# Delta rule: turned late columns as products with the identity, keys times state in level 5, late columns and two turned copies on VectorE

## The chip, the core and the metric

The kernel runs on one core of a Trainium2 chip. Its engines are TensorE (PE; PEld is its weight load), VectorE (DVE), ScalarE (ACT), GpSimd (POOL) and SyncE (SP), which issues transfers. Each engine runs its own instructions in order and waits on semaphores for the others. The metric is the device time of one execution, in microseconds (us).

## What is computed

One layer of an encoder over 2048 tokens: an input projection, a gated delta rule in both directions (4 heads of 128), attention, an output projection and a mixture of experts. The change touches the delta rule alone. In the reference, per head and chunk of tokens:

```python
lower = jnp.where(strict, jnp.einsum('bhncd,bhnsd->bhncs', k_beta, k) * decay, 0.0)
sol = lax.linalg.triangular_solve(eye + lower, rhs, left_side=True, lower=True, unit_diagonal=True)
u, w = sol[..., :DV], sol[..., DV:]
def step(state, xs):
    v_new = u_i - jnp.einsum('bhcd,bhde->bhce', w_i, state)
    o_i = jnp.einsum('bhcd,bhde->bhce', qd_i, state) + jnp.einsum('bhcs,bhse->bhce', a_i, v_new)
    state = state * d_i[..., None, None] + jnp.einsum('bhcd,bhce->bhde', kt_i, v_new)
```

The kernel uses chunks of 128 tokens. It inverts the unit triangular matrix by doubling, applies the inverse to (values less keys times state), and carries the state from chunk to chunk. The backward direction does the same over the reversed sequence.

## The kernel before

`gated_delta` runs 16 rounds (`chunk(i, j)` on each engine); in round t the forward direction (index 0, names ending in f) handles chunk t and the backward one (index 1, b) chunk 15-t, four heads each. Per direction there are four PSUM banks a to d (`bank_fa` ... `bank_bd`, in TensorE's code A, B, C, D).

The inverse T is built in levels n = 1 to 6 (`LEVELS` is 7), each joining blocks of 2^n rows to blocks twice as large. A level n up to 5 is a ring of steps:

- TensorE: Y = M·T into bank a, where M is the masked matrix of level n (`m_t`; for the packed levels 3 to 5 `m_t_packed`, L1133, which computes only the half of the rows that change, f in partitions 0 to 63 and b in 64 to 127, by turns);
- TensorE: T turned (transposed) into bank c (`t_turned`). In packed levels only the late column blocks of T are turned: ScalarE gathers them into `T_late` first (L957), which for b is 128 columns wide with zeros in half of them, and TensorE turns f's four heads and then b's (L1153);
- ScalarE copies Y_f, U_f, Y_b, U_b out of PSUM in this order (L965, L971);
- TensorE: the product with U and Y into bank b (`t_m_t_packed`, L1169; L1160 in levels 1 and 2), here called T·M·T;
- VectorE subtracts the change from T, f then b (L1054). The next level starts when both are done.

Level 6 works on halves: T is turned whole (L1155), `m_t_last` (L1142) writes bank a, ScalarE copies Y_last and U, TensorE computes keys times state into bank a (L1218) and then the last turning product into bank c (L1179). VectorE subtracts keys times state from the values (`v_less_known`, L1057, here the rest subtraction) and U's half (L1060). Then TensorE computes v_new (L1223), VectorE scales it (L1072), and TensorE computes output and state change (L1230 to L1233). VectorE updates the state (L1079).

Between the levels each engine also does the work for the next round, at places fixed by the order of the code: `sums` (L1108), `keys_keys` (L1113, after levels 3 and 4) and `keys_queries` (L1117, after levels 5 and 6) on TensorE; `differences` (L1007), `lower` (L1019 to L1029, after levels 4 and 5), `attend` (L1033) and `first_level` (L1037) on VectorE; `exponents` on ScalarE. GpSimd's `prepare` (L915 to L922) scales keys, queries and decays of the next round in eight operations as soon as its data have landed, and after `lower` makes the 14 masked matrices M (L936). What sets the order everywhere is the code of each engine; there is no scheduler.

Of the kernel before, what the change touches and what calls it, by code (L numbers as in the profile page):

```python
# [10 lines left out]
ACT = mybir.ActivationFunctionType  # L11
# [659 lines left out]
def gated_delta(nc, top, dr, gates):  # L671
# [14 lines left out]
    with ExitStack() as ctx:  # L686
# [139 lines left out]
        T_late = [sb(f"T_late_{d}", [P, H, width]) for d, width in (("f", P // 2), ("b", P))]  # L826
# [40 lines left out]
        PACK = slice(0, P // 2)  # L867
        EARLY = [slice(0, P // 2), slice(P // 2, P)]
# [9 lines left out]
        with nc.Block() as block:  # L878
# [64 lines left out]
            def _(act):  # L943
# [7 lines left out]
                def chunk(i, j, last=False):  # L951
                    t = i * 2 + j
                    for n in range(1, LEVELS):
                        if packed(n):
                            for d in range(2):
                                act.wait_ge(*t_ready[d].now(t, n - 1))
                                act.activation(T_late[d][:, :, OWN[d]].rearrange("p h (m b) -> p h m b", b=1 << n), T_blocks(T[d][j][:, :, :], n, 1 - d), ACT.Copy).then_inc(late_ready[d].sem, 1)  # L957
                        for d in range(2):
# [5 lines left out]
                            elif packed(n):  # L964
                                act.activation(Y[d][OWN[d], :, PACK], banks[d][0][OWN[d], :, PACK], ACT.Copy).then_inc(y_copied[d].sem, 1)  # L965
                            else:
                                act.activation(some_blocks(Y[d][:, :, :], n, d), some_blocks(banks[d][0][:, :, :], n, d), ACT.Copy).then_inc(y_copied[d].sem, 1)
                            if n > 1:
                                act.wait_ge(*u_pe[d].now(t, n - 1))
                                own_rows = OWN[d] if packed(n) else slice(0, P)  # L970
                                act.activation(U[d][own_rows, :, :], banks[d][2][own_rows, :, :], ACT.Copy).then_inc(u_copied[d].sem, 1)  # L971
# [13 lines left out]
            def _(dve):  # L985
                own = Chain(dve, own_dve, 2 * 2 * (H + 3 * (H - 1)))
                for d in range(2):
                    dve.memset(S[d][:, :, :], 0.0)
                    if d:
                        dve.memset(T_late[d][:, :, OWN[1 - d]], 0.0)  # L990
# [48 lines left out]
                def chunk(i, j, last=False):  # L1039
# [4 lines left out]
                    for n in range(1, LEVELS):  # L1044
                        for d in range(2):
# [9 lines left out]
                            else:  # L1055
                                dve.wait_ge(*known_pe[d].now(t))
                                dve.tensor_tensor(rest[d][:, :, :], v_tok[:, j, d], banks[d][0][:, :, :], ALU.subtract).then_inc(rest_ready[d].sem, 1)  # L1057
                                dve.wait_ge(*umu_pe[d].now(t))
                                half = lambda x: x[EARLY[d], :, LATE[d]]
                                dve.tensor_tensor(half(U[d]), half(U[d]), half(banks[d][2]), ALU.subtract).then_inc(u_last[d].sem, 1)  # L1060
                        if not last:
# [32 lines left out]
            def _(pe):  # L1094
# [42 lines left out]
                def m_t_last(j):  # L1137

                    for h in range(H):
# [6 lines left out]
                def t_turned(t, j, n, d):  # L1146

                    pe.wait_ge(*(late_ready[d].now(t, n - FIRST_PACKED + 1) if packed(n) else t_ready[d].now(t, n - 1)))
                    if n > 2:
                        pe.wait_ge(*u_copied[d].now(t, n - 2))  # L1150
                    if packed(n):
                        pe.sem_inc(passed, 1)
                        each_head(lambda h: pe.transpose(C[d][0:OWN[d].stop, h, :], T_late[d][:, h, :], ident[:, :])).then_inc(u_pe[d].sem, 1)  # L1153
                    else:
                        each_head(lambda h: pe.transpose(C[d][:, h, :], T[d][j][:, h, :], ident[:, :])).then_inc(u_pe[d].sem, 1)  # L1155
# [17 lines left out]
                def t_m_t_turned():  # L1173


# [7 lines left out]
                def chunk(i, j, last=False):  # L1183
                    t = i * 2 + j
                    nxt = following(i, j)
                    for n in range(1, LEVELS):

                        if packed(n):
                            m_t_packed(t, j, n)
                        for d in range(2):  # L1190
# [7 lines left out]
                            if n > 1:  # L1198
                                t_turned(t, j, n, d)
                        if n == LEVELS - 1:  # L1200
                            m_t_last(j)
# [12 lines left out]
                    for d in range(2):  # L1214
                        pe.wait_ge(*grown[d].now(t))
                        pe.wait_ge(*y_copied[d].now(t))
# [1402 lines left out]
```

## Time and profile before

| | us |
|---|---|
| median of 3 runs | 3414.82 (3414.48 to 3419.74) |
| profiled execution | 3413.58 |
| its span | 3412.0 |
| mean granted TensorE clock | 0.944 |

Over the span TensorE is busy 2974.9 us (87%), VectorE 2369.2 (69%), ScalarE 1915.8 (56%), GpSimd 539.2 (16%). The delta-rule stage lies between about 680 and 1330 us, a fifth of the span. Matmul passes in single precision appear as two records each, turnings as one. A row of a timeline has start, duration, engine, line, operation, output<-inputs, shapes, count, and in brackets the idle time before it with what ended it. In a table of windows each engine has its busy time and, in brackets, its instructions; the granted clock is a share of 2.4 GHz.

### The profile page before, as it was taken

To read this page: it belongs to the slowest core of one execution; us is meant where nothing else is said; L and a number is where in the kernel's file an instruction comes from. 1 tells how busy PE (TensorE), PEld (TensorE's weight loads), DVE (VectorE), ACT (ScalarE), POOL (GpSimd) and SP (SyncE) were. 2 spreads that over 40 slices of the span, in tenths; PEclk is the share of its full clock that TensorE was granted. 3 is DMA by queue.
4 is the path that set the end of the run, shared out by engine and by line. 5 is a ranking of instruction groups with operands and counts; after the bars stand their busy time and mean duration, and the time that the engine had idled before them with its cause. 6 is when DMAs were issued, how large, how long until landed. Compare 5 with 4: busy or idle time off the path is not lost. (4 is left out here: it accounts for less than half of the span.)

```text
span 3412.0 us, 51271 instructions
## 1 busy us (share of the span) xinstructions
PE 2974.9 (87%) x16920; PEld 2416.2 (71%) x16920; DVE 2369.2 (69%) x2857; ACT 1915.8 (56%) x2444; POOL 539.2 (16%) x582
## 2 busy tenths in 40 slices
PE   7996999578888886999999998999099999999990
PEld 5774887468887785677777775787078888888870
DVE  4554655455555554888888886554379998999977
ACT  4443454234344443788878877222078887888862
POOL 0110000065555550000000000000411101111103
PEclk9998999789999997999999999999599999999995
DMA  4324122221221113000000001544377799977947
GB/s 147 110 104 145 50 71 93 63 80 62 65 88 62 61 62 106 16 13 19 15 18 18 18 6 49 190 175 147 106 272 252 269 352 397 364 249 290 363 179 308
DMA packets 278484, 465.38 MB, mean 136 GB/s; under 512 B 57205, under 2 KB 131957, under 8 KB 277386
## 3 DMA queue, kind: packets, MB, share of 16 engines
q1 hardware_dynamic: 252186, 378.91, 32.1%
q0 software_dynamic: 19456, 60.87, 5.0%
q10 hardware_dynamic: 6768, 24.64, 1.8%
q8 instruction: 43, 0.70, 0.1%
q14 instruction: 31, 0.25, 0.0%
HBM read 357.40 MB, written 107.00 MB: 136 GB/s over the span
## 5 line engine op out<-in xcount | busy, mean ns | idle before, releaser
L1539 DVE TENSOR_TENSOR probs_rest<-probs,probs_first 128x1024 fp32r<-128x1024 f32 x256 | 313.4, 1224 | 83.8 <-ACT probs_first L1595 82.8
L1589 ACT ACTIVATE probs<-scores_by_key 128x1024 f32<-128x1024 f32 x256 | 262.9, 1027 | 139.8 <-PE scores_by_key L1440 139.7
L1525 DVE TENSOR_REDUCE row_max<-scores_by_query 128x1 f32<-128x1024 f32 x251 | 306.2, 1220 | 24.4 <-PE scores_by_query L1452 23.3
L1595 ACT ACTIVATE probs_first<-probs 128x1024 fp32r<-128x1024 f32 x256 | 271.5, 1060 | 8.2
L2316 DVE TENSOR_TENSOR w_piece_rest<-w_up_slots,w_piece_first 128x2048 fp32r<-128x2048 f32 x94 | 215.5, 2293 | 53.6 <-ACT w_piece_first L2237 53.6
L2237 ACT ACTIVATE w_piece_first<-w_gate_slots 128x2048 fp32r x94 | 180.9, 1924 | 125.3 <-issue 73.0
L2316 DVE TENSOR_TENSOR w_piece_rest<-w_down_slots,w_piece_first 128x2048 fp32r<-128x2048 f32 x94 | 215.1, 2289 | 19.9 <-ACT w_piece_first L2237 18.3
L2316 DVE TENSOR_TENSOR w_piece_rest<-w_gate_slots,w_piece_first 128x2048 fp32r<-128x2048 f32 x94 | 215.5, 2292 | 18.1 <-ACT w_piece_first L2237 15.5
L1462 PE MATMUL pv<-probs_first,v_first 128*65 128x512 f32 x512 | 205.6, 402 | 0.7 <-DVE probs_rest L1539 0.7
L2057 POOL DMA_INDIRECT scratch_slot_token<-token_ids,dest x32 | 32.3, 1010 | 1095.5 <-DVE dest L1998 1082.6
L1464 PE MATMUL pv<-probs_rest,v_first 128*65 128x512 f32 x512 | 202.2, 395 | 0.0
L1463 PE MATMUL pv<-probs_first,v_rest 128*64 128x512 f32 x512 | 201.4, 393 | 0.0
L2237 ACT ACTIVATE w_piece_first<-w_down_slots 128x2048 fp32r x92 | 176.8, 1922 | 34.8 <-PE up_psum L2379 34.3
L1054 DVE TENSOR_TENSOR T_f<-T_f,bank_fb 128x256 f32<-128x256 f32 x80 | 33.7, 421 | 211.5 <-PE bank_fb L1169 155.8
L2237 ACT ACTIVATE w_piece_first<-w_up_slots 128x2048 fp32r x94 | 180.0, 1915 | 0.0
L490 PE MATMUL proj_b<-x_first,w_first 128*128 128x512 f32 x384 | 155.3, 404 | 15.7 <-DVE x_rest L615 15.7
L1452 PE MATMUL scores_by_query<-k_first,q_parts 128*128 128x512 f32 x502 | 161.0, 402 | 5.5 <-DVE row_max L1525 4.2
L1435 PE MATMUL scores_by_key<-q_parts,k_first 128*128 128x512 f32 x512 | 163.0, 399 | 0.0
L1440 PE MATMUL scores_by_key<-q_shift,k_rest 65*128 65x512 f32 x512 | 162.2, 398 | 0.2 <-ACT q_shift L1604 0.2
L2379 PE MATMUL gate_psum<-w_piece_first,rows_T_first 128*128 128x512 f32 x376 | 152.7, 406 | 2.7 <-DVE rows_T_rest L2320 2.7
L2379 PE MATMUL down<-w_piece_first,hidden_T_first 128*128 128x512 f32 x376 | 151.9, 404 | 2.7 <-ACT y_block L2258 2.7
L490 PE MATMUL proj_b<-x_first,w_rest 128*128 128x512 f32 x384 | 151.2, 394 | 0.0
(464 smaller groups left out, 8100.8 us busy)
## 6 DMA issues: line engine op xcount, KB each, us to landing
w_gate_slots<-in_w_gate SPq DMA_DIRECT2D x32, 2048.0 KB, 12.9
w_up_slots<-in_w_up SPq DMA_DIRECT2D x32, 2048.0 KB, 15.8
w_down_slots<-in_w_down SPq DMA_DIRECT2D x32, 2048.0 KB, 9.7
scratch_y<-y_block ACTq DMA_DIRECT2D x47, 512.0 KB, 6.4
scratch_y<-zeros_g SPq DMA_DIRECT2D x17, 512.0 KB, 4.9
x_in<-in_x SPq DMA_DIRECT2D x16, 512.0 KB, 4.0
scratch_xT<-xT_tile POOLq DMA_DIRECT2D x16, 512.0 KB, 4.5
scratch_feat<-features SPq DMA_DIRECT2D x8, 1024.0 KB, 4.2
```

Of the source, the lines that this page charges most:

```text
L490: ins = pe.matmul(out, w[:, b % 2, k, :], x[:, k, c * 512:(c + 1) * 512], start=k == 0 and x is x_first and w is w_first, stop=k == KD - 1 ...
L1435: pe.matmul(st[:, s % S_RING, x, :], k_first[:, un.g, keys], flat(q_parts[:, un.j, group(un.g), :]), start=True, stop=False)
L1462: pe.matmul(out, v_first[:, kt, un.g, :], first, start=kt == 0, stop=False)
L1463: pe.matmul(out[0:ATT_D, :], v_rest[:, kt, un.g, :], first, start=False, stop=False)
L1464: ins = pe.matmul(out, v_first[:, kt, un.g, :], rest, start=False, stop=kt == TILES - 1)
L1525: dve.tensor_reduce(peak[:, un.g, x // 2, x % 2:x % 2 + 1], flat(sweep_place(x % room)[:, :, :]), AX.X, ALU.max).then_inc(peaked.sem, 1)
L1539: dve.tensor_tensor(at_slot(p_rest), at_slot(prob), at_slot(p_first).bitcast(F32), ALU.subtract).then_inc(rest_ready.sem, 1)
L1589: act.activation(pair_of(prob[:, s % P_RING, :, :]), pair_of(st[:, s % S_RING, :, :]), ACT.Exp, scale=SCALE).then_inc(exped.sem, 1)
L1595: act.activation(pair_of(p_first[:, s % P_RING, :, :]), pair_of(prob[:, s % P_RING, :, :]), ACT.Copy).then_inc(first_ready.sem, 1)
L2237: act.activation(w_first[:, place(b, j, x), :], src, ACT.Copy).then_inc(w_rounded, 1)
L2316: dve.tensor_tensor(w_rest[:, at_place, :], src, w_first[:, at_place, :].bitcast(F32), ALU.subtract).then_inc(ready.sem, 1)
L2379: ins = pe.matmul(out, x, w[:, at_place, cols:cols + 512], start=start and n == 0, stop=stop and n == 2)
```

## The change

1. In the packed levels the late columns are turned by products with the identity as the moving operand, f and b by turns, each into its own half of the partitions (`t_turned_packed`). `T_late` is 64 columns wide for both directions, with no zeros.
2. The late columns for level n+1 are gathered by VectorE right after the subtractions of level n, ahead of `differences` and `lower`.
3. ScalarE copies Y_f, Y_b and then U in packed levels; in levels 3 and 4 U_f is copied by VectorE instead.
4. Keys times state moves from behind level 6 to level 5, between the turning and T·M·T, as soon as Y is out of bank a; the two rest subtractions move behind VectorE's subtractions of level 5, ahead of `lower` of b; `m_t_last` now waits for both of them, since it writes bank a.

```diff
+        turned_by_vector = lambda n, d: d == 0 and n < LEVELS - 2
@@ ScalarE, chunk, packed levels
-                            for d in range(2):
-                                act.wait_ge(*t_ready[d].now(t, n - 1))
-                                act.activation(T_late[d][:, :, OWN[d]]..., T_blocks(T[d][j][:, :, :], n, 1 - d), ACT.Copy).then_inc(late_ready[d].sem, 1)
+                                act.wait_ge(*y_pe[d].now(t, n))
+                                act.activation(Y[d][OWN[d], :, PACK], banks[d][0][OWN[d], :, PACK], ACT.Copy).then_inc(y_copied[d].sem, 1)
+                            for d in range(2):
+                                if turned_by_vector(n, d):
+                                    continue
+                                act.wait_ge(*u_pe[d].now(t, n - 1))
+                                act.activation(U[d][OWN[d], :, :], banks[d][2][OWN[d], :, :], ACT.Copy).then_inc(u_copied[d].sem, 1)
@@ VectorE, chunk
+                        if packed(n) and turned_by_vector(n, 0):
+                            dve.wait_ge(*u_pe[0].now(t, n - 1))
+                            dve.tensor_copy(U[0][OWN[0], :, :], banks[0][2][OWN[0], :, :]).then_inc(u_copied[0].sem, 1)
...
+                        if packed(n + 1):
+                            for d in range(2):
+                                dve.wait_ge(*t_ready[d].now(t, n))
+                                dve.tensor_copy(T_late[d]..., T_blocks(T[d][j][:, :, :], n + 1, 1 - d)).then_inc(late_ready[d].sem, 1)
+                        if n == LEVELS - 2:
+                            for d in range(2):
+                                dve.wait_ge(*known_pe[d].now(t))
+                                dve.tensor_tensor(rest[d][:, :, :], v_tok[:, j, d], banks[d][0][:, :, :], ALU.subtract).then_inc(rest_ready[d].sem, 1)
@@ TensorE
+                def m_t_last(t, j):
+                    for d in range(2):
+                        pe.wait_ge(*rest_ready[d].now(t))
...
-                        each_head(lambda h: pe.transpose(C[d][0:OWN[d].stop, h, :], T_late[d][:, h, :], ident[:, :])).then_inc(u_pe[d].sem, 1)
+                def t_turned_packed(t, n):
+                    for d in range(2):
+                        pe.wait_ge(*u_copied[d].now(t, n - 2))
+                        pe.wait_ge(*late_ready[d].now(t, n - FIRST_PACKED + 1))
+                    for h in range(H):
+                        for d in range(2):
+                            ins = mm(C[d][OWN[d], h, :], T_late[d][:, h, :], ident[:, :], start=True, stop=True)
+                def keys_state(t, j):
+                    for d in range(2):
+                        pe.wait_ge(*grown[d].now(t))
+                        pe.wait_ge(*y_copied[d].now(t, LEVELS - 2))
+                        each_head(lambda h: mm(A[d][:, h, :], kg[d][j][:, h, :], S[d][:, h, :], start=True, stop=True)).then_inc(known_pe[d].sem, 1)
```

VectorE between the subtractions of level 3 and those of level 4 (T with 32 columns x 8 and 16 x 16 blocks), before:

```order
L1054 TENSOR_TENSOR T_f<-T_f,bank_fb 128x32x8
L1054 TENSOR_TENSOR T_b<-T_b,bank_bb 128x32x8
L1048 REGISTER_ALU
L1054 TENSOR_TENSOR T_f<-T_f,bank_fb 128x16x16
L1054 TENSOR_TENSOR T_b<-T_b,bank_bb 128x16x16
```

and after the change:

```order
L1059 TENSOR_TENSOR T_f<-T_f,bank_fb 128x32x8
L1059 TENSOR_TENSOR T_b<-T_b,bank_bb 128x32x8
L1067 COPY T_late_f<-T_f 128x256
L1067 COPY T_late_b<-T_b 128x256
L1049 COPY U_f<-bank_fc 64x512
L1053 REGISTER_ALU
L1059 TENSOR_TENSOR T_f<-T_f,bank_fb 128x16x16
L1059 TENSOR_TENSOR T_b<-T_b,bank_bb 128x16x16
```

The two late copies and the copy of U_f have come between them from ScalarE.

TensorE in level 5, from the turning of the late columns to the first of the T·M·T products, before:

```order
L1153 MATMUL bank_fc<-ident_c,T_late_f 64x128 x4
L1153 MATMUL bank_bc<-ident_c,T_late_b 128x128 x4
L1165 REGISTER_ALU
L1169 MATMUL bank_fb<-Y_f,U_f 128x64
L1169 MATMUL bank_bb<-Y_b,U_b 128x64
```

and after, from the last pair of turning products:

```order
L1175 MATMUL bank_fc<-ident_c,T_late_f 64x128
L1175 MATMUL bank_bc<-ident_c,T_late_b 64x128
L1181 ISA
L1182 REGISTER_ALU
L1183 MATMUL bank_fa<-state_f,k_grown_f 128x128 x4
L1183 MATMUL bank_ba<-state_b,k_grown_b 128x128 x4
L1197 MATMUL bank_fb<-Y_f,U_f 128x64
L1197 MATMUL bank_bb<-Y_b,U_b 128x64
```

Keys times state of both directions (eight products) now stands between them.

VectorE from the subtractions of level 5 to U's last subtraction, before:

```order
L1054 TENSOR_TENSOR T_f<-T_f,bank_fb 128x8x32
L1054 TENSOR_TENSOR T_b<-T_b,bank_bb 128x8x32
L1019 SCALAR_TENSOR_TENSOR T_b<-bank_bd,scalars,level_masks 128x128 x4
L1023 SCALAR_TENSOR_TENSOR L_T_b<-bank_bd,scalars,decay_b 128x128 x4
L1028 REGISTER_ALU
L1029 TENSOR_TENSOR T_b<-T_b,ident_c 128x512
L1032 REGISTER_ALU
L1033 TENSOR_TENSOR attn_T_f<-bank_fd,decay_f 128x512
L1057 TENSOR_TENSOR v_less_known_f<-v_tokens,bank_fa 128x512
L1060 TENSOR_TENSOR U_f<-U_f,bank_fc 64x4x64
L1057 TENSOR_TENSOR v_less_known_b<-v_tokens,bank_ba 128x512
L1060 TENSOR_TENSOR U_b<-U_b,bank_bc 64x4x64
```

and after:

```order
L1059 TENSOR_TENSOR T_f<-T_f,bank_fb 128x8x32
L1059 TENSOR_TENSOR T_b<-T_b,bank_bb 128x8x32
L1071 TENSOR_TENSOR v_less_known_f<-v_tokens,bank_fa 128x512
L1071 TENSOR_TENSOR v_less_known_b<-v_tokens,bank_ba 128x512
L1021 SCALAR_TENSOR_TENSOR T_b<-bank_bd,scalars,level_masks 128x128 x4
L1025 SCALAR_TENSOR_TENSOR L_T_b<-bank_bd,scalars,decay_b 128x128 x4
L1030 REGISTER_ALU
L1031 TENSOR_TENSOR T_b<-T_b,ident_c 128x512
L1034 REGISTER_ALU
L1035 TENSOR_TENSOR attn_T_f<-bank_fd,decay_f 128x512
L1063 TENSOR_TENSOR U_f<-U_f,bank_fc 64x4x64
L1063 TENSOR_TENSOR U_b<-U_b,bank_bc 64x4x64
```

The two rest subtractions have moved ahead of `lower` of b.

## Rows read from the trace of the kernel before

**Rows 1.** Windows by stage: us, busy of PE, PEld, DVE, ACT, POOL, clock, DMA, GB/s

```profile
708.00:1287.00 579.00, 505.30 (x5198) 464.93 (x5197) 319.98 (x867) 243.53 (x511) 320.84 (x337) 0.98 0.20 65
...
1287.00:1328.00 41.00, 31.84 (x287) 28.65 (x285) 9.59 (x24) 12.91 (x28) 0.00 (x0) 0.79 0.04 14
```

**Rows 2.** Table of waits, 708 to 1287: us in total, times, longest

```profile
PE bank_fb L1169 <- ACT U_b L971: 52.5, 45, 1.2
```

**Rows 3.** Timeline, VectorE, one round: start, us, engine, line, operation

```profile
989.98 0.42 DVE L1054 TENSOR_TENSOR T_f<-T_f,bank_fb 128x256 f32<-128x256 f32 x1 [3.12 <-PE bank_fb L1169]
...
995.01 0.42 DVE L1054 TENSOR_TENSOR T_f<-T_f,bank_fb 128x256 f32<-128x256 f32 x1 [4.28 <-PE bank_fb L1169]
...
1000.03 0.42 DVE L1054 TENSOR_TENSOR T_f<-T_f,bank_fb 128x256 f32<-128x256 f32 x1 [1.61 <-PE bank_fb L1169]
...
1001.74 1.12 DVE L1023 SCALAR_TENSOR_TENSOR L_T_b<-bank_bd,scalars,decay_b 128x128 f32<-128x128 f32 x4
...
1006.50 0.41 DVE L1060 TENSOR_TENSOR U_f<-U_f,bank_fc 64x256 f32<-64x256 f32 x1 [0.81 <-PE bank_fc L1179]
...
1008.60 0.68 DVE L1072 TENSOR_TENSOR v_new_f<-bank_fb,scalars 128x512 f32<-128x512 f32 x1
```

**Rows 4.** Timeline, TensorE, level 4 (rows x1: first of 16 passes)

```profile
991.00 0.27 PE L1133 MATMUL bank_fa<-T_f,M_T_f 128*64 128x64 f32 x1
...
991.61 0.63 PE L1153 MATMUL bank_fc<-ident_c,T_late_f 128*64 128x128 f32 x4
...
992.07 0.60 PE L1153 MATMUL bank_bc<-ident_c,T_late_b 128*128 128x128 f32 x4
...
993.90 0.29 PE L1169 MATMUL bank_fb<-Y_f,U_f 64*128 64x64 f32 x1 [1.22 <-ACT U_b L971]
```

**Rows 5.** Timeline, ScalarE, level 4

```profile
990.76 0.42 ACT L957 ACTIVATE T_late_b<-T_b 128x256 f32<-128x256 f32 x1
...
993.17 0.58 ACT L971 ACTIVATE U_b<-bank_bc 64x512 f32<-64x512 f32 x1
```

**Rows 6.** Timeline, TensorE, level 6 and after (1005.78: first of 16)

```profile
1002.91 1.16 PE L1117 MATMUL bank_bd<-q_channels,k_channels 128*128 128x128 f32 x8 [0.30 <-DVE L_T_b L1023]
...
1003.90 1.06 PE L1218 MATMUL bank_fa<-state_f,k_grown_f 128*128 128x128 f32 x8
...
1005.78 0.27 PE L1179 MATMUL bank_fc<-U_f,Y_last_f 64*64 64x64 f32 x1
...
1006.96 1.16 PE L1223 MATMUL bank_fb<-v_less_known_f,U_f 128*128 128x128 f32 x8 [0.50 <-DVE U_f L1060]
...
1009.33 0.49 PE L1230 MATMUL bank_fd<-state_f,q_grown_f 128*128 128x128 f32 x2 [0.16 <-DVE v_new_f L1072]
```

**Rows 7.** Timeline, VectorE, copies within SBUF in the first round

```profile
705.46 0.74 DVE L999 CAST pick_chunk<-pick_in 96x128 fp32r x1
...
706.12 0.17 DVE L1000 COPY scalars<-gate_table 128x28 f32 x1
...
706.88 0.71 DVE L1000 COPY scalars<-gate_table 128x28 f32 x1
```

**Rows 8.** Timeline, GpSimd, beside level 4

```profile
990.94 1.29 POOL L919 TENSOR_TENSOR decay_b<-decay_b,upto 128x512 f32<-128x512 f32 x1
...
993.40 1.28 POOL L922 TENSOR_TENSOR q_grown_b<-q_channels,grow_b 128x512 f32<-128x512 f32 x1
```

**Rows 9.** Timeline, VectorE, first_level in two rounds

```profile
738.69 1.32 DVE L1037 TENSOR_TENSOR U_f<-ident_c,M_T_f 128x512 f32<-128x512 f32 x1
...
739.93 1.21 DVE L1037 TENSOR_TENSOR U_b<-ident_c,M_T_b 128x512 f32<-128x512 f32 x1
...
1009.82 3.38 DVE L1037 TENSOR_TENSOR U_f<-ident_c,M_T_f 128x512 f32<-128x512 f32 x1
```

**Rows 10.** Timeline, VectorE, first subtraction of two successive rounds

```profile
784.76 0.42 DVE L1054 TENSOR_TENSOR T_f<-T_f,bank_fb 128x256 f32<-128x256 f32 x1 [1.15 <-PE bank_fb L1160]
...
824.01 0.42 DVE L1054 TENSOR_TENSOR T_f<-T_f,bank_fb 128x256 f32<-128x256 f32 x1 [1.13 <-PE bank_fb L1160]
```

More of the change, by code:

```diff
@@ L825, in gated_delta @@
         Y, Y_last = big("Y"), big("Y_last")
-        T_late = [sb(f"T_late_{d}", [P, H, width]) for d, width in (("f", P // 2), ("b", P))]
+        T_late = [sb(f"T_late_{d}", [P, H, P // 2]) for d in ("f", "b")]
         late_ready, passed = ct("late_ready", PACKED), sem("c_passed")
@@ L955, in chunk @@
                             for d in range(2):
-                                act.wait_ge(*t_ready[d].now(t, n - 1))
-                                act.activation(T_late[d][:, :, OWN[d]].rearrange("p h (m b) -> p h m b", b=1 << n), T_blocks(T[d][j][:, :, :], n, 1 - d), ACT.Copy).then_inc(late_ready[d].sem, 1)
-                        for d in range(2):
+                                act.wait_ge(*y_pe[d].now(t, n))
[5 more added lines that the diff above has]
+                                act.activation(U[d][OWN[d], :, :], banks[d][2][OWN[d], :, :], ACT.Copy).then_inc(u_copied[d].sem, 1)
+                        for d in range(0 if packed(n) else 2):
                             act.wait_ge(*y_pe[d].now(t, n))
@@ L1135, in m_t_packed @@
                                 ins.then_inc(y_pe[d].sem, 1)
-                def m_t_last(j):
+                def m_t_last(t, j):
+                    for d in range(2):
+                        pe.wait_ge(*rest_ready[d].now(t))
+                    pe.sem_inc(passed, 1)
                     for h in range(H):
@@ L1171, in t_m_t_packed, with t_m_t_turned @@
                                 ins.then_inc(tmt_pe[d].sem, 1)
-                def t_m_t_turned():
+                def t_m_t_turned(t):
+                    for d in range(2):
+                        pe.wait_ge(*y_copied[d].now(t))
+                        pe.wait_ge(*u_copied[d].now(t))
+                    pe.sem_inc(passed, 1)
                     for h in range(H):
@@ L1197, in chunk @@
                                 pe.wait_ge(*state_ready[d].last(i, j))
-                            if n > 1:
+                            if n > 1 and not packed(n):
                                 t_turned(t, j, n, d)
+                        if n == LEVELS - 2:
+                            keys_state(t, j)
                         if n == LEVELS - 1:
-                            m_t_last(j)
+                            m_t_last(t, j)
                         elif packed(n):
@@ L1213, in chunk @@
                                 keys_queries(*nxt, n - 5)
-                    for d in range(2):
-                        pe.wait_ge(*grown[d].now(t))
-                        pe.wait_ge(*y_copied[d].now(t))
-                        pe.wait_ge(*u_copied[d].now(t))
-                        each_head(lambda h: mm(A[d][:, h, :], kg[d][j][:, h, :], S[d][:, h, :], start=True, stop=True)).then_inc(known_pe[d].sem, 1)
-                    t_m_t_turned()
+                    t_m_t_turned(t)
                     for d in range(2):
```

21 lines of the change are left out of this document (8 added, 13 removed).

## The prediction

> **What bounds the kernel now.** I read the windows by stage first, then the table of waits of the delta-rule stage, then one round of it in order of time on each engine. The stage holds 16 rounds; 15 of them, from the first round's first T_f subtraction to the last round's, fill 579 us, in which TensorE is busy 87% (505.3), VectorE 55%, ScalarE 42%, GpSimd 55% [rows 1]. In the levels TensorE is not short of work but of inputs: the longest wait that ends at it is the product T·M·T (L1169) waiting for ScalarE's copy of U_b, 52.5 us in 45 waits [rows 2]. That is three waits in each of 15 rounds, one per packed level (3, 4, 5).
>
> One round serves as the example. Its level 4 opens at S = 989.98, the start of VectorE's subtraction T_f of level 3, and ends 5.03 us later at 995.01; level 5 takes 5.02, to 1000.03 [rows 3]. Inside: M·T starts at S+1.02 (991.00), the turning of f at S+1.63 (991.61), that of b ends at 992.67, and T·M·T starts at 993.90 [rows 4]. Between lie ScalarE's copies Y_f, U_f, Y_b and U_b in that order, the last ending at 993.75 [rows 5]. So a level is a closed ring over four engines, and what ends last in it is ScalarE's queue. The late copies T_late lie on ScalarE until 991.18 and are over before TensorE can turn them at 991.61 [rows 4, 5].
>
> Level 6 runs from 1000.03 to 1009.33, when the output products begin. Its ring is: T_b and L_T_b by VectorE until 1002.86 [rows 3]; keys-queries product of b 1002.91, keys times state from 1003.90 to 1005.78 (1.88), then the last turning product, U_f subtraction at 1006.50, products for v_new 1006.96, and the output products at 1009.33 [rows 3, 6]. From there TensorE is busy without a gap until the next round.
>
> **The change part by part**, in us of a round, at full clock.
>
> *Level 3 and level 4, copies.* U_f goes to VectorE, beside U_b on ScalarE, and U_b no longer queues behind U_f. Turnings of f and b by turns end together: 16 passes of 64 columns of output, f and b on different halves. M·T is such a pair of halves and issues 16 passes in 0.61 (991.00 to 991.61), so a pair of 64 moving columns costs under 0.08 [rows 4]; with 128 moving columns, the passes of keys times state cost 1.88/16 = 0.12 each [rows 6]. If halves run side by side, eight pairs take 0.94 and a tail, and end where the two turnings end now (S+2.69). If they did not, it would be 1.88, 0.9 more in each of three levels; I take the first, since M·T has the same two halves. Then ScalarE's U_b (0.58) ends at S+3.29 and VectorE's copy of 512 columns from PSUM (0.68, as v_new) at S+3.39 [rows 3, 5], and T·M·T starts some 0.13 later at S+3.54 in place of S+3.92: **−0.38** in level 3, **−0.38** in level 4. In level 3 VectorE's other work (T_late copies, four decay operations) ends before the turned bank is there, so the copy does not queue.
>
> *The late columns on VectorE.* Six copies of 256 columns, SBUF to SBUF. Without a wait each is between 0.17 (a copy of 28 columns) and 0.42 (a subtraction of 256): I take 0.27, between the two and nearer to the copy, since a subtraction reads two operands [rows 3, 7]. They stand behind the two subtractions, so they start at S+0.72 and, unhindered, end at S+1.25, before the M·T product leaves TensorE at S+1.63: nothing. That cover is 0.38 wide. But GpSimd runs at this time, back to back: q_grown_f until decay_b starts at 990.94, then decay_b, k_grown_b and q_grown_b to 994.68 [rows 8]. The trace has copies of this kind beside GpSimd: CAST of 128 columns took 0.74 and COPY of 28 columns 0.71 at 705.46 and 706.88 with GpSimd's masks running; the COPY at 706.12, directly behind such a CAST, took 0.17 [rows 7]. And VectorE's subtractions of two SBUF tiles in first_level took 1.32 and 1.21 in place of 0.68: each waited for one whole GpSimd instruction, in 12 rounds of 15 [rows 9]. So a copy waits until GpSimd's instruction ends. In level 4 the wait r of the first is, from the GpSimd starts of fourteen rounds, 0.06 to 1.12, mean 0.59 (0.62 in the round shown: 990.32 to 990.94). Then GpSimd's next instruction goes ahead (1.23), and the second copy after it. T_late is there at S + 0.72 + 0.59 + 0.27 + 1.23 + 0.27 + 0.05 = S+3.13, against the cover's S+1.63: **+1.50** in level 4. Level 3's copies fall between k_tail_f and k_tail_b, level 5's behind GpSimd's last instruction: 0 there.
>
> The page "SBUF — State Buffer" of the Trainium skill (Who interferes with whom) says that a 2-port VectorE operation, which an fp32 SBUF-to-SBUF copy can be, and a GpSimd instruction exclude each other for a whole instruction, and that a VectorE operation with one SBUF input in the ordinary mode never contends. By its second half the copies would cost 0 here if they ran in the ordinary mode (0.42 each); the 0.71 COPY speaks for the first.
>
> *Keys times state in level 5.* It comes behind the turning product on TensorE, which is free from S+2.57. The gap until T·M·T (S+3.92) is 1.35 wide, the two products are 1.88 long [rows 4, 6]; level 5 has U_f and U_b on ScalarE still, so nothing else gets faster. T·M·T then starts near S+4.42: **+0.50**.
>
> *Level 6, from S6 = 1000.03.* Removed from TensorE's chain: 1.88. Added on VectorE ahead of lower(b): two rest subtractions, 1.22 (0.61 apart, as two such 512-column operations in a row are); lower(b) ends at S6+4.05 in place of 2.83 [rows 3]. The new wait of m_t_last for both rests ends near S6+2.0, where it started at 1.9: the keys-queries product behind it waits for lower(b) anyhow. Keys-queries b 4.10, last turning 5.09 (0.99 later, as 1002.91 to 1003.90), U_f subtraction 5.81, v_new products 6.27 and 7.33, output products 8.27. Now it is 9.30: **−1.03**. Cover: attend(f) ends at 5.25, before the U_f subtraction; ScalarE's copies end by 4.5, before 5.09.
>
> Sum with a successor round: −0.38 − 0.38 + 1.50 + 0.50 − 1.03 = +0.21; times 15 = +3.2. The last round has no GpSimd work and runs at a mean granted clock of 0.79 [rows 1]; its parts give −1.3, to which I add nothing. Against the profiled execution (3413.58, span 3412.0) this is +1.9, so 3415.5; the median of the three runs is 1.24 above the profiled one, so I forecast **3416.7**. A measurement of this kernel can tell about 0.2%, 6.8 us, from no change.
>
> **Rivals.**
> (a) *Both late copies slip through one gap of GpSimd*, as the 0.17 COPY did [rows 7]. Then T_late is ready at S+0.72+r+0.52, past the cover by 0.29 on average: round −1.00, sum −16.3, 3398.5. Against it: U_f and U_b of first_level never did [rows 9].
> (b) *The copies don't meet GpSimd at all* (ordinary mode). Round −1.29, sum −20.7, 3394.
> (c) *The copy is passed over until GpSimd has nothing left.* U_f took 3.38 in 3 of 15 rounds, through four GpSimd instructions [rows 9]. In level 4 GpSimd goes on to 994.68, so T_late comes at 995.2, and the level pays 3.95 in place of 1.50: +2.45 a round. This turns the result **slower**: from 3 such rounds of 15 it is +7, beyond what can be told from no change with the forecast's 2; in half of them 3436, in all 3453. For it: GpSimd is back to back here too. Against: the three cases all began within 0.04 of a GpSimd start, and so did the other twelve.
> (d) *The clock.* Six of the 15 rounds last 39.0 to 39.3 (784.76 to 824.01 is 39.25) in place of 38.2, 6.0 in all, and the stage's mean granted clock is 0.98, the last round's 0.79 [rows 1, 10]: TensorE was at 1.2 GHz for a part of them and at 2.4 GHz in the round shown. The change puts real products where turnings stood, which fills the same time. If the clock then stays at 2.4 GHz, −6 and some −2 in the last round: 3408.7 with the forecast's rest. TensorE's stall in level 4 works the other way, so I take 0. The page "TensorE: Matmul & The Clock Gate" (Part 4: PE-mode transpose) says that transposes do not count as busy for the clock gate the way products do; by it (d) would come true.
>
> **How the numbers follow.** Forecast 0.35 (3409 to 3425: two rounds with r near 0 may miss a gap at 1.2 each, a few may fall to (c)); (a) 0.18; (b) 0.13, with (d) down to 3388; (d) alone 0.12; (c) in half the rounds or more 0.12; products not side by side 0.04 (3 x 0.9 x 16 = +43); something else 0.06. Most below 3390 and above 3440 is left out: range 3390 to 3440. Faster than 3408: (a), (b), half of (d) and tails, 0.44. Within: 0.27. Slower than 3421.6: (c), halves not side by side, the forecast's upper tail, 0.29.
>
> **What would show it.** Right: the T_late copies of level 4 take 0.9 and 1.5 in the mean, T·M·T of level 4 waiting for TensorE's turning and this for VectorE; level 4 lasts 6.2 in place of 5.03 and level 5 5.5 in place of 5.02; S6 to the output products takes 8.3. Wrong: both copies at 0.3 (b), only the first long (a), single copies of 3 to 5 us (c), all rounds of equal length (d). If VectorE is late with U_f in level 3 or 4, the term −0.38 fails; if the level 6 ring does not shorten, ScalarE or TensorE holds it there and not lower(b).

## The result and the profile after

The changed kernel takes **3451.57 us** (median of 4 runs, 3443.15 to 3458.57), the kernel before, beside it, 3414.65. The ratio is 1.0106, 95% interval 1.0079 to 1.0134: 37 us **slower**, clear of noise though it is only 1.1%, and above the forecast range. The profiled execution took 3454.47 us, its span 3452.7, at a mean granted clock of 0.941. The line numbers of this section are those of the changed kernel: L1059 subtraction of a level, L1067 late copies, L1049 copy of U_f on VectorE, L1175 turning products, L1183 keys times state, L1197 T·M·T, L1134 and L1188 the two products of levels 1 and 2, L1261 the state change.

The fifteen rounds lie between 713.37 and 1334.88: 621.5 us where they took 578.5 (708.39 to 1286.90). So the stage alone explains the loss: +43.0. The windows of the changed kernel (columns as in [rows 1]) show that its rounds are not alike: the whole, then round 1, round 7 and round 13, counted from 0:

```profile
713.37:1334.88 621.51, 517.96 (x5553) 477.74 (x5553) 385.20 (x986) 197.28 (x390) 326.36 (x336) 0.96 0.20 62
756.02:801.66 45.64, 37.40 (x372) 34.43 (x371) 25.74 (x67) 13.15 (x26) 21.37 (x22) 0.89 0.27 83
1007.88:1052.86 44.98, 36.48 (x372) 33.48 (x371) 25.39 (x67) 13.16 (x26) 21.36 (x22) 0.92 0.25 80
1258.04:1296.33 38.29, 33.01 (x373) 30.62 (x372) 25.07 (x67) 13.15 (x26) 21.42 (x22) 1.00 0.23 71
```

Round 13 is what I had priced: 38.29, where an undisturbed round before with the same place near the loop's end (14) took 38.23 and my sum said 38.44. The others are not. The six rounds 1, 3, 5, 7, 9 and 11 take 41.8 to 45.6, the even ones up to 42.7. The code of a pass through the loop holds two rounds, so each of these six odd rounds ends where TensorE branches back. The table of waits of the stage (what waits, for what, us in total, times, longest) shows what is there:

```profile
PE bank_fc L1175 <- DVE T_late_b L1067: 24.4, 21, 1.9
PE bank_fb L1197 <- DVE U_f L1049: 23.6, 30, 0.8
PE bank_bd L1128 <- DVE L_T_b L1025: 20.1, 15, 1.3
PE bank_fa L1134 <- issue: 10.9, 6, 2.1
PE bank_fb L1188 <- issue: 8.2, 6, 2.1
```

Three of these follow from what I had named: the turnings wait for T_late_b, T·M·T waits 23.6 us for U_f in place of U_b's 52.5 [rows 2], and the keys-queries product of b waits for `lower` of b, which now stands behind the rest subtractions. The two with "issue" are new: six times each, 19.1 us, TensorE waited for nothing that other engines did. At the end of round 5 they read, on TensorE's timeline:

```profile
958.29 1.06 PE L1261 MATMUL bank_bc<-v_new_b,k_tail_b 128*128 128x128 f32 x8
960.93 1.15 PE L1134 MATMUL bank_fa<-T_f,M_T_f 128*128 128x128 f32 x8 [1.58 <-issue]
...
964.78 1.05 PE L1188 MATMUL bank_fb<-Y_f,U_f 128*128 128x128 f32 x8 [1.80 <-issue]
```

And the queue that carries TensorE's instructions is busy in the stage (queue, kind: packets, MB, share). Before, from 708 to 1287 us:

```profile
q8 instruction: 9, 0.15, 0.1%
```

After, from 713 to 1335 us:

```profile
q8 instruction: 64, 1.05, 0.7%
```

Before, none of its packets falls between 773 and 1253 us: the loop's code stays in the engine. After, nine packets of 16 KB come in every pass, for example at 956, 958, 963, 969, 979, 997, 1011, 1018 and 1035 us, and again from 1043 on. The first three of them fit the two idle times: the second packet starts at 958.28 and takes 1.03, and TensorE goes on at 960.93; the third starts at 962.52 and takes 0.96, and TensorE goes on at 964.78. Per round TensorE has 24 matmuls and 24 weight loads more (5553 against 5193 of each in 15 rounds): a turning is one pass, a product in single precision two.

**VectorE against GpSimd** behaved as forecast. Round 13, VectorE:

```profile
1264.22 0.29 DVE L1067 COPY T_late_f<-T_f 128x256 f32<-128x256 f32 x1
1264.42 0.29 DVE L1067 COPY T_late_b<-T_b 128x256 f32<-128x256 f32 x1
...
1268.62 0.78 DVE L1067 COPY T_late_f<-T_f 128x256 f32<-128x256 f32 x1
1269.33 1.38 DVE L1067 COPY T_late_b<-T_b 128x256 f32<-128x256 f32 x1
```

GpSimd in the same round:

```profile
1267.96 1.29 POOL L923 TENSOR_TENSOR k_grown_f<-k_channels,grow_f 128x512 f32<-128x512 f32 x1
1269.19 1.37 POOL L924 TENSOR_TENSOR q_grown_f<-q_channels,grow_f 128x512 f32<-128x512 f32 x1
1270.49 1.34 POOL L921 TENSOR_TENSOR decay_b<-decay_b,upto 128x512 f32<-128x512 f32 x1
```

and TensorE behind them:

```profile
1270.96 0.29 PE L1175 MATMUL bank_fc<-ident_c,T_late_f 128*64 128x128 f32 x1 [1.30 <-DVE T_late_b L1067]
```

Free, a copy takes 0.29. In level 4 the first waits for the end of k_grown_f (some 0.5), the second for the whole of q_grown_f (0.29 + 1.09). In the even rounds, however, level 3's second copy is caught too. Round 12, VectorE:

```profile
1225.31 0.30 DVE L1067 COPY T_late_f<-T_f 128x256 f32<-128x256 f32 x1
1225.53 1.38 DVE L1067 COPY T_late_b<-T_b 128x256 f32<-128x256 f32 x1
```

GpSimd:

```profile
1222.70 1.04 POOL L917 TENSOR_TENSOR k_tail_b<-k_tokens,scalars 128x512 f32<-128x512 f32 x1 [2.04 <-DMA v_tokens<-scratch_tok]
1224.18 1.27 POOL L921 TENSOR_TENSOR decay_f<-decay_f,upto 128x512 f32<-128x512 f32 x1 [0.45 <-ACT decay_f L949]
1225.42 1.34 POOL L923 TENSOR_TENSOR k_grown_f<-k_channels,grow_f 128x512 f32<-128x512 f32 x1
```

In round 13 GpSimd waits for the data of k_tail_b until 1265.74, in round 12 they come 4 us earlier, measured from the level's start (1262.74 and 1223.83), so its row of four back-to-back operations begins in level 3. This is so in rounds 0, 2, 4, 6, 8, 10 and 12, at +1.2 in level 3 (6.41 against 5.21) where nothing else disturbs it. In five of them the first copy of level 4 then takes only 0.28 or 0.29, and in four of these level 4 lasts 5.5 to 5.7 in place of 6.0.

Against fifteen rounds like round 13 (574.4) the stage is 47.2 longer. The ends of the six odd rounds, 3.5 to 4.2 longer than those of the even ones, make 22.9 of it, level 3 12.7, level 5 9.9 and level 4 2.9 (1.2 too much in all, as round 13's own end is 0.07 longer than most). Level 5 had one late copy of 1.10, in round 11, and all others at 0.29 or less; but for that one its share goes with the granted clock, which lies under 1.00 in seven rounds and as low as 0.88.

### The profile page after: what moved, and what is told of

Same layout as the page of the kernel before. It is cut to its first block and busy times, and to the rows that moved or that the text cites. A ratio compares the mean times of both kernels' runs of the same rounds, so it can differ in the third digit from the quotient of the medians.

```text
span 3452.7 us, 52072 instructions
## 1 busy us (share of the span) xinstructions
PE 2988.0 (87%) x17304; PEld 2431.0 (70%) x17304; DVE 2437.2 (71%) x2984; ACT 1866.5 (54%) x2316; POOL 545.2 (16%) x582
## 5 line engine op out<-in xcount | busy, mean ns | idle before, releaser
L490 PE MATMUL proj_b<-x_rest,w_first 128*128 128x512 f32 x384 | 152.2, 396 | 0.0
## 6 DMA issues: line engine op xcount, KB each, us to landing
w_gate_slots<-in_w_gate SPq DMA_DIRECT2D x32, 2048.0 KB, 12.7
```

The source lines that it names most:

```text
L490: ins = pe.matmul(out, w[:, b % 2, k, :], x[:, k, c * 512:(c + 1) * 512], start=k == 0 and x is x_first and w is w_first, stop=k == KD - 1 ...
```

## The experiments

The two suspects were, first, TensorE's longer program and, second, the late copies on VectorE. The first four runs shared 19 runs of the kernel before (median 3414.26), the next four 7 (3415.13), the last three 25 (3413.39).

**Longer program alone.** The kernel before, with its work unchanged:

```diff
                         elif packed(n):
+                            for _ in range(20):
+                                pe.sem_inc(passed, 1)
                             t_m_t_packed(t, n)
```

> The kernel before with 20 semaphore increments more on TensorE in each packed level (120 in the loop body of two rounds), placed where TensorE waits for ScalarE anyway; nothing else differs. Theory 'code': the changed kernel loses about 4 us at each of six returns of the loop because TensorE's loop body has grown past what its instruction memory keeps, so it is loaded again each time. Then this one, whose body grows by more than the change's 96 recorded instructions, loses about 6 x 4 = 24 us: 3435 to 3445, with instruction packets inside the stage (64 there in the changed kernel, 9 before) and TensorE idle on 'issue' at every second round's end. Theory 'rounds': the 4 us come from something the change does at the end of a round (rest, keys times state, data landing): then 3412 to 3418 and no more instruction packets than before.

Measured: 3524.42, ratio 1.0322 (1.0305 to 1.0339). The code was fetched again (67 packets between 690 and 1450 us, where the kernel before has 15), and of the first twelve rounds the odd ones were some 3.9 longer than the even ones. Only TensorE's program had grown, and in the whole execution queue q8 went from 43 to 97 packets while the other instruction queue stayed at 31: so q8 is TensorE's. But the rounds were 44 and 48 long: in the first five, with twenty increments in a row, each of levels 3 to 5 lasts 1.0 to 1.8 longer, in part at a lower clock (0.89 in the stage in place of 0.98), so the total says nothing about the fetch. The padding was too coarse; e10 and e11 mend this.

**Transposes back.** The changed kernel, part 1 of the change undone:

```diff
                     for d in range(2):
+                        pe.wait_ge(*late_ready[d].now(t, n - FIRST_PACKED + 1))
                         pe.wait_ge(*u_copied[d].now(t, n - 2))
...
-                    for h in range(H):
-                        for d in range(2):
-                            ins = mm(C[d][OWN[d], h, :], T_late[d][:, h, :], ident[:, :], start=True, stop=True)
...
+                        each_head(lambda h: pe.transpose(C[d][0:OWN[d].stop, h, :], T_late[d][:, h, :], ident[:, :])).then_inc(u_pe[d].sem, 1)
```

> The changed kernel with part 1 undone alone: the late columns are turned as transposes again, f's four and then b's, with T_late of b 128 columns wide. Theory 'code': TensorE's loop body is as long as before, no loading at the loop's return: 24 us less than the changed kernel, and some more since f is turned 0.4 us earlier: 3418 to 3428. VectorE's late copies still wait for GpSimd in level 4 (1.5 a round) and in level 3 of every second round. Theory 'rounds': it stays within 5 us of the changed kernel's 3451.6.

Measured: 3407.83, ratio 0.9977 (0.9963 to 0.9991), better than I had said. 16 packets, no stall at the return, twelve of the rounds 37.1 to 38.2. Level 3's late copies took 0.29 each in every round but the first, where one took 3.61; level 4's still queued.

**Late copies back on ScalarE.** The changed kernel, part 2 undone:

```diff
                         if packed(n):
+                            for d in range(2):
+                                act.wait_ge(*t_ready[d].now(t, n - 1))
+                                act.activation(T_late[d]..., T_blocks(T[d][j][:, :, :], n, 1 - d), ACT.Copy).then_inc(late_ready[d].sem, 1)
...
-                        if packed(n + 1):
-                            for d in range(2):
-                                dve.wait_ge(*t_ready[d].now(t, n))
-                                dve.tensor_copy(T_late[d]..., T_blocks(T[d][j][:, :, :], n + 1, 1 - d)).then_inc(late_ready[d].sem, 1)
```

> The changed kernel with part 2 undone alone: ScalarE makes the late copies again. Theory 'queue behind GpSimd': level 4 gets its 1.5 us a round back and level 3 its 1.2 us in about half the rounds, 15 x 1.5 + 8 x 1.2 = 32, less what a shorter round makes of the clock: 3415 to 3425; the loading at the loop's return stays (about 64 instruction packets in the stage). If the late copies are harmless, it stays at 3445 to 3455.

Measured: 3415.25, ratio 1.0004 (0.9993 to 1.0015). Even rounds 36.83 (one of 38.44), the six odd ones 40.4 to 41.1, 70 packets.

**Both back.** The two edits together; what is left of the change is the order of the copies with U_f on VectorE (part 3) and keys times state in level 5 (part 4).

> The changed kernel with parts 1 and 2 undone: transposes, late copies on ScalarE; what stays is U_f on VectorE in levels 3 and 4, ScalarE's new order, and keys times state in level 5. Theory: no loading, no waiting for GpSimd. Per round -0.47 -0.47 (levels 3 and 4) +0.5 (level 5) -1.0 (level 6) = -1.4, times 15 = -22: 3388 to 3398, faster than the kernel before. Rival: the level 6 ring is held by ScalarE or the clock takes the gain back: 3405 to 3418.

Measured: 3388.18, ratio 0.9925 (0.9908 to 0.9941). All rounds 36.76 to 36.86. So e3 lies 27 above e4 and e2 20 above it. Both add up to 3435, 17 less than the changed kernel takes, so the two meet somewhere.

**Part of the products.** On e4, products in levels 3 and 4 (e5) and in level 3 (e6), transposes in the other packed levels:

```diff
+                    if n in (3, 4):
...
+                        for h in range(H):
+                            for d in range(2):
+                                ins = mm(C[d][OWN[d], h, :], T_late[d][:, h, OWN[d]], ident[:, :], start=True, stop=True)
```

> The kernel of e4_both_old (late columns on ScalarE, transposes) with the turnings of levels 3 and 4 as products by turns, level 5 as transposes. Per two rounds TensorE then has 64 recorded instructions more than e4's 1505 (two levels, two directions, four heads, two rounds, one matmul and one weight load more each: 64), so 1569; e3, with all three levels, had 1601 to 1605. Theory A (the loop body outgrows what TensorE's instruction store keeps, with an edge between 1505 and 1605): either it is still kept, then 16 packets of instructions between 690 and 1450 us and rounds of 36.8, time as e4, 3386 to 3392; or it isn't, then some 60 packets, odd rounds +4 and 3408 to 3416. Nothing between. Theory B (the cost lies in the products themselves, in proportion to their number): two thirds of e3 - e4 = 27, so 3406, with the packets at any number.

> As e5_prod_34, with products in level 3 alone: 32 recorded instructions more per two rounds than e4, 1537. Theory A: kept if the edge is above it, then 3386 to 3392 with 16 packets; otherwise 3408 to 3416 with some 60 packets. If e5 is kept, this must be too. Theory B: a third of 27, so 3397. Together with e5 it places the edge between 1505 and 1537, 1537 and 1569, or 1569 and 1605.

Measured: e5 3387.62, ratio 0.9921 (0.9905 to 0.9938); e6 3389.53, 0.9925 (0.9904 to 0.9945); 17 and 16 packets, rounds of 36.66 to 36.77 and 36.77 to 36.84 (e6's first 37.14). Two thirds of the products cost nothing, and the last third, in e3, 27 us. That is the edge of theory A, not a price of the products.

**Small padding.** As e1 with 5 increments in place of 20, on the kernel before (e10) and on e5 (e11):

> The kernel before with 5 semaphore increments of TensorE ahead of T.M.T in each packed level, 30 per loop body of 1505 recorded instructions: 1535, where e6_prod_3 (1537) was kept. Theory A: no packets in the loop, odd rounds without +3.5 to +4; the increments cost what they cost in time: e1 had 20 per level and levels 1.7 longer, 0.085 each, so up to 0.4 a level, 3 x 0.4 x 15 = 19 if all of it lies on the path: 3418 to 3434. Theory B (any padding of TensorE's program brings the stall at the return): +24 on top, 3440 and more.

> The kernel of e5_prod_34 (kept, 1569 per two rounds) with the same 5 increments per packed level as e10, 30 per loop body, so 1599, where e3 with 1601 to 1605 was not kept. Theory A: packets of instructions in the loop (60 or more from 690 to 1450 us), odd rounds longer than even ones by 3.5 to 4, and the time is e5's 3387.6 plus what the same padding costs in e10 (0 to 19) plus 24 to 30: 3412 to 3437. Theory B (only real work counts): e5 plus e10's cost, 3388 to 3407, even and odd rounds alike.

Measured: e10 3413.46, ratio 1.0000 (0.9990 to 1.0010); e11 3411.56, 0.9992 (0.9982 to 1.0003), which is 24 above e5. The same thirty increments cost nothing in one kernel and 24 us in the other. Instruction packets of e10, from 714 to 1289 us:

```profile
q8 instruction: 9, 0.15, 0.1%
```

of e11, from 711 to 1286 us:

```profile
q8 instruction: 63, 1.03, 0.7%
```

Waits of TensorE for issue in e11's stage:

```profile
PE bank_fa L1135 <- issue: 11.3, 6, 2.1
PE bank_fb L1196 <- issue: 8.0, 6, 2.1
```

and e11's rounds 6 and 7, an even and an odd one:

```profile
944.18:980.93 36.75, 32.75 (x364) 30.53 (x363) 22.30 (x61) 15.36 (x32) 21.43 (x22) 1.00 0.12 42
980.93:1021.74 40.81, 34.66 (x364) 32.22 (x363) 22.30 (x61) 15.35 (x32) 21.34 (x22) 0.96 0.30 93
```

The ends of the six odd rounds are 3.6 to 4.4 longer than those of the even ones, 24.4 in all, of which the waits for issue show 19.3. The stall is shown apart from any work.

**The changed kernel below the edge.** The whole change, late copies on VectorE too, with transposes in level 5 alone:

> The changed kernel whole, but with the turnings of level 5 as transposes; those of levels 3 and 4 stay products, late copies stay on VectorE, keys times state in level 5. TensorE's recorded instructions per two rounds fall from 1605 to about 1570, which e5_prod_34 (1569) showed to be kept. Theory A (edge): no packets inside the loop, 16 in place of 64 to 69 from 690 to 1450 us, no stall at the return, level 3's copies collide only now and then, and the time is that of e2_turnings_old, 3403 to 3413: 40 us gained by a third of the products. Theory B (the products, in proportion to their number, or their meeting with the late copies): a third of the distance from 3451.6 to 3407.8 back, so 3437.

Measured: 3426.26, ratio 1.0028 (1.0016 to 1.0040). In the stage 10 packets and no wait for issue above 0.2: a third of the turnings takes back 25 us (0.0078 of the ratio), and level 3's second copy is caught in the first round alone. But it isn't the 3403 to 3413 of theory A, and 18 above e2. Here is what products cost beside late copies that queue. From e9's table of waits:

```profile
PE bank_fc L1184 <- DVE T_late_b L1069: 20.5, 15, 1.9
```

and from that of e2, with transposes:

```profile
PE bank_bc L1175 <- DVE T_late_b L1069: 6.2, 13, 0.7
PE bank_fc L1175 <- DVE T_late_f L1069: 4.3, 5, 2.9
```

Products by turns need both copies before the first can start; a transpose of f runs while b's copy waits. With first copies alike (0.4) level 4 lasts 5.6 in e9 and 5.0 in e2: +0.6, an estimated 9 us in 15 rounds. The rest goes with the clock, 0.95 in e9's stage and 0.99 in e2's. (The two profiled executions lie 26 apart in the stage, the medians 18 apart in all: in the profiles the clock's share is an estimated 17.) In e9's rounds 1, 2, 5, 11 and 13 the first copy took 1.31 to 1.44, and all five rounds last 41.3 to 41.9; of the ten others, with at most 1.14, seven last 37.8 to 38.4, and three are longer at a lower clock, with a first copy of 1.00 or less. Round 11 on VectorE:

```profile
1161.07 1.44 DVE L1069 COPY T_late_f<-T_f 128x256 f32<-128x256 f32 x1
1162.44 1.35 DVE L1069 COPY T_late_b<-T_b 128x256 f32<-128x256 f32 x1
```

TensorE:

```profile
1164.04 0.29 PE L1184 MATMUL bank_fc<-ident_c,T_late_f 128*64 128x128 f32 x1 [1.93 <-DVE T_late_b L1069]
```

and the windows around it, whose granted clock is the third number from the right:

```profile
1160.00:1166.50 6.50, 3.79 (x54) 3.27 (x53) 4.06 (x5) 1.76 (x4) 6.16 (x5) 0.96 0.00 0
1166.50:1173.00 6.50, 6.50 (x49) 5.93 (x48) 3.83 (x13) 1.53 (x4) 1.22 (x1) 0.52 0.00 0
1173.00:1186.00 13.00, 11.04 (x121) 10.17 (x120) 9.30 (x21) 2.13 (x5) 6.20 (x8) 1.00 0.00 0
```

After an idle time of 1.93 TensorE runs at 1.2 GHz for most of 6.5 us. In e2 the same copies (1.45 and 1.35 in round 3) left it 0.56 and 0.67 of idle time, and that round lasts 38.23 at a clock of 1.00. That the idle time brings the drop is read from this order; no run shows it apart.

**Part 3 alone.** The kernel before with Y_f, Y_b, U on ScalarE and U_f on VectorE in levels 3 and 4:

> The kernel before with one part of the change alone: ScalarE copies Y_f, Y_b, U and VectorE takes U_f in levels 3 and 4; late columns stay on ScalarE, turnings are transposes, keys times state stays in level 6. Forecast's own terms: -0.38 in each of levels 3 and 4 (levels of 4.65 in place of 5.03), level 5 and level 6 as before: -0.76 x 15 = -11.4, so 3403. e4 showed level 4 at 4.58, -0.45: by that -13.5, 3401. If the rounds of 39.0 to 39.3 of the kernel before also go, as they went in e4, 6 more: 3395. Rival: e4's gain came only with keys times state in level 5, then 3410 to 3414 here.

Measured: 3396.41, ratio 0.9941 (0.9919 to 0.9963). Fifteen rounds of 37.23 to 37.31; levels 3 and 4 last 5.27 and 4.58 where they took 5.71 and 5.02. Twice 0.45 is 13.5 in 15 rounds, and the six long rounds of the kernel before are gone with their 6.0. The stage at full clock, with the turnings still transposes, and behind it that of e5, with products in levels 3 and 4 and late copies on ScalarE, and that of e9, with the same products and late copies on VectorE:

```profile
713.72:1272.62 558.90, 496.57 (x5193) 458.36 (x5193) 357.79 (x897) 230.46 (x480) 309.43 (x335) 1.00 0.21 67
713.72:1264.14 550.42, 490.37 (x5433) 457.76 (x5432) 334.06 (x897) 230.60 (x480) 322.80 (x335) 1.00 0.22 68
711.60:1309.88 598.28, 518.08 (x5433) 480.76 (x5433) 378.70 (x987) 197.13 (x390) 324.43 (x335) 0.95 0.20 63
```

**A version that beats both.** On e4, keys times state of b behind T·M·T of level 5 (`keys_state` takes the directions as an argument):

```diff
                         if n == LEVELS - 2:
-                            keys_state(t, j)
+                            keys_state(t, j, (0,))
...
                             t_m_t_packed(t, n)
+                            if n == LEVELS - 2:
+                                keys_state(t, j, (1,))
```

> The kernel of e4_both_old with keys times state of b moved behind T.M.T of level 5, that of f left ahead of it. e4's level 5 lasts 5.55 where the kernel before had 5.02, since both products (1.88) don't fit the gap of 1.35 before T.M.T. With one of them (0.94) level 5 should last 5.0 to 5.1 (-0.45 to -0.5 a round), and b's product fills TensorE's wait for VectorE's subtraction at the start of level 6: -7 in 15 rounds, 3379 to 3383. Rival 1: VectorE's rest subtraction of b comes later and pushes lower(b) behind it, which opens the output products of level 6: +0.3 to +0.6 there, then 3386 to 3392, as e4 or worse. Rival 2: the keys-queries product of f in level 5 is pushed by it and the ring of level 5 with it: 0 gain, 3388.

Measured: 3380.87, ratio 0.9897 (0.9881 to 0.9914), the fastest of all, 34 us below the kernel before. Its interval overlaps e4's, but the rounds differ clearly: 36.51 to 36.58 (the first 36.88) against 36.76 to 36.86. On TensorE:

```profile
1019.61 1.06 PE L1180 MATMUL bank_fa<-state_f,k_grown_f 128*128 128x128 f32 x8
1020.97 0.29 PE L1194 MATMUL bank_fb<-Y_f,U_f 64*128 64x64 f32 x1 [0.30 <-ACT U_b L967]
1022.00 1.16 PE L1180 MATMUL bank_ba<-state_b,k_grown_b 128*128 128x128 f32 x8
```

Level 5 lasts 5.00 in place of e4's 5.55, as expected, and level 6 with its tail 16.98 in place of 16.68: half of that is given back, as rival 1 had it, though what is late there I did not follow up.

## Why the prediction was wrong

**The step that failed** is one that isn't in the sum: "eight pairs take 0.94 and a tail" priced the doubled passes of the turning on the engine, and nowhere the instructions that they are. The count was known (16 passes where four plus four transposes stood, three levels, every round); what it does to the loop was not asked. With 1385 matmuls and weight loads in two rounds (5193 and 5193 in 15), and some 120 other records of TensorE, 1505 in all, the loop is kept; with 1449 (e5, e9) too; with 1481 (e3, the changed kernel), or 1449 and thirty increments (e11), it is fetched again at every return, at some 4 us. This term alone takes the time out of the range: e9, without it, lies inside at 3426.26. Three pairs of kernels that lie on both sides of the edge give its price: the changed kernel over e9 26.6 us by the ratios, e11 over e5 24, e3 over e4 27 (the first and the last with a third of the products, or all of them, in it).

The page "Runtime: NRT & Kernel Launch" of the Trainium skill (Instruction fetch mechanics) gives TensorE's store as 128 KiB, 2048 instructions, refilled in blocks of 16 KiB (256 instructions). It also says that a taken branch to code outside the current window of two pages stalls until that code is fetched. By its figures nine packets per pass are an estimated nine blocks, up to 2304 instructions and more than the store's eight; the packets of 16 KB and the stalls at the return agree. Its window of two pages, 512 instructions, does not: the loop before has 1505 recorded instructions and returns without a fetch, so here the measurement decides, and TensorE keeps more than two pages. How many instructions that leave no record lie in the loop, no run here shows. Counted in the traces, e5 and e9 have 1573 records in two rounds and e11 1603 (the expectations' 1569 and 1599 are four too few), so the edge is known only as lying between these two.

The other steps, by round 13 (38.29), against round 14 before (38.23), whose end is 0.07 longer than most as round 13's is:

| term | forecast | round 13 less round 14 before |
|---|---|---|
| level 3: U_f on VectorE | −0.38 | −0.50 (5.21 against 5.71) |
| level 4: same, and late copies | −0.38 + 1.50 | +0.97 (6.00 against 5.03) |
| level 5: keys times state | +0.50 | +0.60 (5.63 against 5.03) |
| level 6 and tail | −1.03 | −1.02 (16.75 against 17.78) |
| round | +0.21 | +0.06 |

- *Halves side by side*: right. Pairs follow each other at 0.11.
- *The copy waits for one whole GpSimd instruction, then they alternate*: right in level 4 of all 15 rounds, where the second copy took 1.34 to 1.39 (means 0.69 and 1.37, forecast 0.9 and 1.5). No copy of the changed kernel was starved, so rivals (a), (b) and (c) did not come; but one copy in e2's first round took 3.61, as (c) had it.
- *"Level 3's copies fall between k_tail_f and k_tail_b"*: right in the odd rounds, where the first copy took at most 0.58, and wrong in seven even ones. It had been read from rounds of one length. With the stall at every second round's end the next data land at another place of the level. e9, e2: without the stall it holds but for the first round.
- *The late copies' price*: right for one round: level 4 lasts 6.00 in round 13 and 4.50 in e3, which has ScalarE make them, +1.50. For the kernel, 22.5 in 15 rounds were too small. e9 less e5 is 0.0107, 37 us, and the changed kernel less e3 0.0102, 35. With transposes it is less, 0.0052 or 18 us (e2 less e4); what the products add to that, 0.0051 or 17 us (e9 less e2), is the double wait by an estimated 9, and the rest goes with the clock.
- *Rival (d), a change of clock*: it was to raise the clock; that of the stage fell from 0.98 to 0.96. That the kind of instruction is what counts is not borne out: e4 and e7 keep the transposes and stand at 1.00, as do e11's even rounds with products. What could go with a drop here, and is not shown as its cause, is idle time of TensorE ahead of it: 1.2 us at T·M·T in three levels of each round before (52.5 in all, [rows 2]), where six rounds were long; in e7, where none was, 41.1 in all; 1.9 at once in e9's round 11. Which idle time is enough stays open: many rounds before had the same waits and ran at 1.00. The page "TensorE: Matmul & The Clock Gate" of the Trainium skill (Part 4: PE-mode transpose), by which (d) would have come true, says that transposes do not count as busy in the same way; here e4, whose turnings are all transposes, and e5, where products make 16 more matmuls a round, both have all their rounds at 1.00.
- *The last round*: forecast −1.3, with nothing for the clock. In the profiled executions, from its first T_f subtraction to its last output copy, it took 39.4 before and 37.2 after, −2.2, at a clock of 0.78 and 0.86.

By the ratios the way from the best of the change to the change runs: parts 3 and 4 alone 0.9925; late copies to VectorE 0.9977; products in levels 3 and 4 1.0028; products in level 5 also, and so the fetch, 1.0106. The first step gains 26 us, the others lose 18, 17 and 27.

The range failed for the same reason: every rival but the clock's was one more wait or more passes, each at the price of a row, and none an engine's own supply of instructions. (c) in all rounds was put at 3453, near the number, but its cause did not occur; and by its own times (995.2 less 991.61) a level pays 3.59 and not 3.95, which makes it 3448.

## What to carry to other kernels

Before instructions are added to a loop whose code stays in an engine, look at the instruction queue of the trace: if it is silent during the loop, ask how near the code is to where it stops being silent, since the step from there is not gradual (0 us for 64 more, 24 us for 30 after that). Move a copy from a waiting engine to VectorE only where GpSimd is not working in a row, and then don't make one consumer wait for two such copies. A clean round that agrees with the sum says little if the rounds differ: measure the effect of a period of two rounds too.

## What was not expected of the hardware

- TensorE's instructions: a loop of 1505 to 1573 recorded ones draws no packets for twelve rounds, one of 1603 to 1625 draws nine packets of 16 KB in each pass and stalls TensorE at two places behind the branch, 1.6 to 2.1 us at the first and 0.2 to 2.1 at the second.
- Five semaphore increments in a row ahead of a product that waits anyway cost nothing (e10, ratio 1.0000); twenty came with 1.0 to 1.8 us more a level, part of it the clock (e1).
- One idle time of 1.93 us of TensorE was followed by a stretch of 6.5 us at a granted clock of 0.52; in e11's even rounds, with 0.8 in each of levels 3 and 4, the clock stayed at 1.00.
